# Decode value sums: which TensorE column strip takes which key block, and how many value columns

### What does this kernel compute?

```python
k_past = cache_k[j, page_table].reshape(nb, -1, N_ATT_HEADS, 2, ATT_HD)
v_past = cache_v[j, page_table].reshape(nb, -1, N_ATT_HEADS, 2 * ATT_HD)
o = diff_attn_sample(q, k, v, k_past, v_past, rel_bias, lam)
# in diff_attn_sample
w = diff_weights(jnp.concatenate([lp, ln], axis=-1), lam)
return (jnp.einsum('bhqk,bkhe->bqhe', w[..., :p], v_past)
        + jnp.einsum('bhqk,bkhe->bqhe', w[..., p:], v_new))
```

### What does the change do?

Before, the four column strips of the array (output partitions from 0, 32, 64 and 96) took the two key blocks of a group by the two halves of the value columns: four matmuls of 256 columns for a group, one in each strip. Now key block k of a token goes to strip k % 4 with all 512 columns: two matmuls of 512 columns for a group, in strips 0 and 1 for an even group and in strips 2 and 3 for an odd one. ScalarE's four copies for a token are of 8x512 in place of 8x256, and the 0/1 matrix has 8 columns in place of 16.

```diff
-def quarter(i, half):
-    return 32 * (2 * i + half), slice(half * BLK // 2, (half + 1) * BLK // 2)
+STRIPS = 4
+STRIP = P // STRIPS
+def strip(i):
+    return slice(STRIP * i, STRIP * i + DEC)
...
                 if b_:
-                    pe.wait_ge(dec_sums_kept, 2 * SUB * b_)
-                for half in range(2):
-                    q, v = quarter(0, half)
-                    pe.matmul(o[q:q + 8, v], s[0:DEC, b_, PAGES, :], z[0:DEC, TILES, 2 * AW:3 * AW][:, v],
-                              start=True, stop=False, skip_group_check=True)
+                    pe.wait_ge(dec_sums_kept, STRIPS * b_)
+                pe.matmul(o[strip(0), :], s[0:DEC, b_, PAGES, :], z[0:DEC, TILES, 2 * AW:3 * AW],
+                          start=True, stop=False, skip_group_check=True)
             pe.wait_ge(values_landed[g % len(vpages)], 16 * (g // len(vpages) + 1))
             for i in range(SUB):
-                for half in range(2):
-                    q, v = quarter(i, half)
-                    m = pe.matmul(o[q:q + 8, v], s[:, b_, j * SUB + i, :], vpages[g % len(vpages)][:, i, v],
-                                  start=(j == 0 and i > 0), stop=(j == NG - 1), skip_group_check=True)
+                k = j * SUB + i
+                m = pe.matmul(o[strip(k % STRIPS), :], s[:, b_, k, :], vpages[g % len(vpages)][:, i, :],
+                              start=(0 < k < STRIPS), stop=(k >= PAGES - STRIPS), skip_group_check=True)
             m.then_inc(value_slots_free, 1)
...
                 m = pe.matmul(b[:, 2 * h:2 * h + 2], obs[:, b_, h * P:(h + 1) * P],
-                              parts_sum[:, h * P // (AW // 2), 2 * h:2 * h + 2], start=True, stop=True)
+                              parts_sum[:, 2 * h:2 * h + 2], start=True, stop=True)
...
         def keep(b_):
             act.wait_ge(dec_sums_done, b_ + 1)
-            for i in range(SUB):
-                for half in range(2):
-                    q, v = quarter(i, half)
-                    act.copy(obs[q:q + 8, b_, v], ps[7][q:q + 8, v]).then_inc(dec_sums_kept, 1)
+            for i in range(STRIPS):
+                act.copy(obs[strip(i), b_, :], ps[7][strip(i), :]).then_inc(dec_sums_kept, 1)
```

More of the change, by code:

```diff
@@ L127, in shape_constants @@
     rep = (part[None, :] % DEC == np.arange(DEC)[:, None]).astype(np.float32)
-    small = np.zeros((P, 16 + 16 + DEC + P + 1 + 16), np.float32)
-    for half in range(2):
-        for r in range(8):
-            small[:, 41 + P + 8 * half + r] = (part % 32 == r) & (part // 32 % 2 == half)
+    small = np.zeros((P, 16 + 16 + DEC + P + 1 + 8), np.float32)
+    for r in range(8):
+        small[:, 41 + P + r] = part % 32 == r
     small[:, 40 + P] = part % (P // PG)
@@ L264, in program @@
     rep = sb("rep", [DEC, P])
-    small = sb("small", [P, 16 + 16 + DEC + P + 1 + 16])
-    parts_sum = small[:, 41 + P:41 + P + 16].rearrange("p (a c) -> p a c", a=2)
+    small = sb("small", [P, 16 + 16 + DEC + P + 1 + 8])
+    parts_sum = small[:, 41 + P:41 + P + 8]
     io128 = small[:, 40:40 + P]
@@ L840, in turned @@
         def turned(b_):
-            pe.wait_ge(dec_sums_kept, 2 * SUB * (b_ + 1))
+            pe.wait_ge(dec_sums_kept, STRIPS * (b_ + 1))
             b = vbank()
```

### Where does the old version spend its time?

The page is one execution under the profiler, slowest core; times in us unless marked ns, Lnnn a source line. Parts: engine busy times, 40 slices in busy tenths (PEclk is TensorE's granted clock), DMA queues, the critical chain, the costliest instruction groups (busy, mean ns, idle before and its releaser), DMA issues.

```text
span 3471.9 us, 57975 instructions
## 1 busy us (share of the span) xinstructions
PE 3051.1 (88%) x17950; PEld 2020.8 (58%) x17950; DVE 2645.9 (76%) x5836; ACT 409.0 (12%) x978; POOL 1624.3 (47%) x1447
## 2 busy tenths in 40 slices
PE   6976677899677999999998899898777999999997
PEld 3452233797533666666665784887534666666654
DVE  5997773496999888988777131588999888988777
ACT  1112221111100100000000100112100000000000
POOL 3767650010077666667665000010077655667664
PEclk9985568999889999999999999999899999999998
DMA  5889976124299999999999318233399999999998
GB/s 205 305 277 351 335 274 188 42 69 146 92 361 388 408 410 410 402 410 410 409 410 385 98 73 96 94 104 110 105 402 404 403 410 410 406 409 410 409 410 334
DMA packets 299985, 1021.70 MB, mean 294 GB/s; under 512 B 57806, under 2 KB 59254, under 8 KB 296639
## 3 DMA queue, kind: packets, MB, share of 16 engines
q0 software_dynamic: 188928, 687.95, 51.3%
q1 hardware_dynamic: 84928, 324.07, 24.3%
q10 hardware_dynamic: 25982, 7.72, 2.7%
HBM read 1013.91 MB, written 5.72 MB: 294 GB/s over the span
## 4 chain that ended last, share of the span: by engine, by line
PE 42%; DMA 20%; DVE 19%; issue 12%; POOL 4%; ACT 1%; DVEq 1%; POOLq 0%; SPq 0%; ACTq 0%
PE ps L1046 8%; PE ps L1037 7%; DMA hn<-peer_v_in,area 7%; DMA hn<-peer_u_in,area 6%; PE ps L918 5%; PE ps L760 5%; PE ps L748 5%; PE ps L969 4%; DMA area<-peer_u_in,area 3%; DVE area L1529 3%; DVE area L1538 3%; DVE area L1952 2%; PE ps L957 2%; PE ps L930 2%; POOL area L654 2%
## 5 line engine op out<-in xcount | busy, mean ns | idle before, releaser
L654 POOL DMA_INDIRECT area<-peer_u_in,area x396 | 488.0, 1232 | 895.4 <-DVE area L1952 409.4
L1046 PE MATMUL ps<-area 128*128 128x512 f32 x1600 | 742.1, 607 | 35.4 <-DVE area L1940 34.5
L1037 PE MATMUL ps<-hT,area 128*128 128x256 f32 x3200 | 723.3, 379 | 0.0
L1037 PEld LDWEIGHTS ps<-hT,area 128*128 128x128 f32 x3200 | 608.0, 190 | 168.2 <-issue 95.8
L654 POOL DMA_INDIRECT area<-peer_v_in,area x396 | 458.1, 1157 | 369.2 <-DVE xs L1957 164.8
L1046 PEld LDWEIGHTS ps<-area 128*128 128x128 f32 x1600 | 294.6, 192 | 340.7 <-issue 338.6
L1952 DVE CUSTOM_DVE_ANT_0 area<-area,hn 128x1024 f32<-128x1024 f32 x384 | 456.6, 1225 | 32.6 <-DMA area<-peer_u_in,area 26.4
L957 PEld LDWEIGHTS ps<-area 128*128 128x128 bf16 x6144 | 186.2, 97 | 189.1 <-issue 163.7
L957 PE MATMUL ps<-area 128*128 128x32 bf16 x6144 | 192.5, 177 | 116.4 <-DVE area L1843 114.3
L1957 DVE SCALAR_TENSOR_TENSOR xs<-area,xs 128x1024 f32<-128x1024 f32 x192 | 246.3, 1283 | 42.8 <-DMA area<-peer_v_in,area 28.2
L1957 DVE SCALAR_TENSOR_TENSOR hn<-area,hn 128x1024 f32<-128x1024 f32 x192 | 246.0, 1281 | 40.9 <-DMA area<-peer_v_in,area 36.8
(11 more groups left out here) (270 smaller groups left out, 3537.2 us busy)
## 6 DMA issues: line engine op xcount, KB each, us to landing
area<-peer_v_in SPq DMA_DIRECT2D x256, 512.0 KB
area<-peer_ut_in SPq DMA_DIRECT2D x200, 512.0 KB
area<-wq_in SPq DMA_DIRECT2D x8, 2048.0 KB, 19.1
hn<-peer_ut_in SPq DMA_DIRECT2D x28, 512.0 KB, 3.6
gain<-peer_ut_in SPq DMA_DIRECT2D x28, 512.0 KB, 3.5
area<-w_in_c_in SPq DMA_DIRECT2D x6, 2048.0 KB, 8.1
area<-w_in_a_in SPq DMA_DIRECT2D x5, 2048.0 KB, 11.6
area<-peer_u_in,area POOLq DMA_INDIRECT x396, 9.4
```

Of the source, the lines that this page charges most:

```text
L654: pool.indirect_dma_start(ring[r], None, ins[what + str(l)], bass.IndirectOffsetOnAxis(ap=idx[:, i:i + 1], axis=0)).then_inc(rows_landed[r ...
L1037: m = pe.matmul(ps[c % 2][:, 0:DT * P], us[c][:, k, :], hT[:, k, 0:DT * P], start=(k == 0), stop=(k == KD - 1))
L1046: m = pe.matmul(ps[2 + 2 * t + h][:, :], cT[:, c % 2, t * P:(t + 1) * P], vs[c % 2][:, h * 512:(h + 1) * 512], start=False, stop=False, sk ...
```

### What were the times without the change?

| | before |
|---|---|
| median of 3 runs | 3489.97 us (3482.62 to 3490.02) |
| the profiled execution, own time | 3473.72 us |
| its span | 3471.9 us |
| mean granted TensorE clock | 0.93 of full speed |
| busy: TensorE, VectorE, GpSimd, ScalarE | 88%, 76%, 47%, 12% |
| value sums (`values`, matmuls of 128x256) | from 238.9 to 542 us of the span |

### What was predicted before the run?

Between 239 and 545 us no single engine was the bound, but a looped chain of gather, landing, value sums and slot release. Isolated groups 7 us plus copies 1 us on 3490 us gave 3498 us, range 3484 to 3514.

### Did it help?

Change in run time: +0.25%.

| | before | after |
|---|---|---|
| median of 20 runs each | 3482.98 us (3478.86 to 3490.66) | 3494.60 us (3480.18 to 3501.89) |
| ratio, 95% interval | | 1.0025 (1.0015 to 1.0035) |
| the profiled execution, own time | 3473.72 us | 3497.47 us |
| its span | 3471.9 us | 3495.7 us |
| granted clock, span / 240 to 550 us | 0.930 / 0.62 | 0.936 / 0.71 |

The ratio is +8.7 us on 3483 us; the medians stand 11.6 us apart. Of those 24 us, 14.8 lie in the stage of the value sums: from the first of them to the first matmul of the output projection it takes 328.8 us (241.8 to 570.6) in place of 314.0 us (238.9 to 552.9). The other 9 us lie ahead of the stage and behind it, where the code is the same.

A forecast was written before the change was run, and what follows sets the result against it.

The forecast's parts named there:

- the copies: ScalarE's four copies for a token: from 1.53 us to perhaps 2.3 us, mostly hidden, 1 us in all.
- the longer matmuls: Value sums of isolated groups, two strips with twice the columns: up to 15 us more on the chain, 7 us counted.
- How four column strips work side by side: TensorE's value sums: isolated group 1.04 us at full clock, about 1.9 us at half; two back to back near 1.83 us.
- the new token's own matmul now stands ahead of the first group: Strip 0 at a token's start: first group waits behind this matmul; mostly hidden, within the copies' 1 us in all.
- Of the 29.5 us on the chain: Value sums on the loop of gather, landing, summing, slot free: about 18 us are isolated groups, some 18 of them.
- I count half, 7 us: Value slots freed later often only shorten a queue, DMA engines being 93% busy: half of up to 15 us counts.
- the way to the other side: TensorE: denser work could bring full clock, prompt matmuls up to twice as fast, ending near 3478 us; chance of faster 0.13.

### Why was the prediction right in its total and wrong in its reason?

The forecast was 3498 us, 8 us over the 3490 us that the first three runs of before gave; over twenty runs before takes 3483.0 us, and the change measured 3494.6 us, a ratio of 1.0025 (1.0015 to 1.0035), that is 8.7 us. The total and the sign came out, but one term of the sum, the copies, was far too small, and another, the longer matmuls, came to less than its 7 us wherever the copies were kept short. That the two errors met in a total near +8 us is luck.

Two words are needed. A token boundary is the stretch from the start of a token's copies out of PSUM to the moment at which VectorE takes its added-up strips; sums over boundaries are of the first seven of the eight tokens, in one profiled execution. An isolated group is the value sums of 256 keys with no other group beside them.

**The main cause.** ScalarE copies a decode token's sums out of PSUM in four copies, and these have grown from 8x256 to 8x512, from 1.53 to 2.38 us for a token. The bank is in use until the last copy ends. Before, at the first boundary, a prompt matmul of 2.08 us covered the copies; now the next token's matmuls wait for them (8.7 us in all in place of 1.7 us), the adding up of the strips comes later, and VectorE, which must take its result before it goes on with the keys, waits 13.5 us in place of 5.0 us. The boundaries add up to 50.8 us in place of 43.8 us. With the changed matmuls kept and the copies put back to 8x256 (the upper half of the columns not copied) the kernel took 1.0005 of the time before (0.9993 to 1.0016). With the copies merged into one of 128x512, 0.59 us long and with the whole sum kept, it took 0.9991 (0.9982 to 1.0000). With them cut into sixteen, 3.01 us, it took 1.0045 (1.0032 to 1.0058). From the merged to the cut copies that is 2.42 us more for a token and 18.8 us for the kernel, so about 7.8 us for each us on average: nearly one for one over eight tokens.

**How four column strips work side by side: right.** The prediction said that a group alone would fill two strips in place of four and take 1.04 us at full clock and 1.9 us at half clock, and that two groups back to back would stay near 1.83 us. Measured: 1.03 and 1.88 us for one, and for two in a row 1.04 us at a granted clock of 1.00 and 1.90 us at 0.50. The Trainium skill ("TensorE: Matmul & The Clock Gate", Part 3, Packing small matmuls) says that the array can be addressed in 32x32 tiles and that several matmuls then run in it at the same time. This trace agrees for tiles that lie side by side in the columns, as two groups in four strips take hardly longer than one in two.

**"ScalarE's four copies grow ... to perhaps 2.3 us ... mostly hidden, 1 us in all": the step that failed.** The size was right (2.38 us). That they stay hidden was not: the changed kernel takes some 7 us more with wide copies than with narrow ones (1.0025 against 1.0005), and 11.8 us more than with one short copy (1.0025 against 0.9991). What covered the copies at the first boundary was 2.08 us of one prompt matmul at half clock, against 1.53 us; 2.38 us exceed it. The trace of before has both durations, and the prediction did not set them against each other. The prediction added that the new token's own matmul now stands ahead of the first group. Put into another strip, beside that group, it left the time at 1.0024 (1.0009 to 1.0039), so this part counted for nothing that could be measured.

**"Of the 29.5 us on the chain I take about 18 us to be isolated groups ... I count half, 7 us": the way was right, the net price was not.** The prediction expected up to 15 us more of value sums on the chain of waits, and there they hold 46 us in place of 29.5 us. But half of that as the price is not what the runs show. With narrow copies the changed matmuls cost +1.7 us net, with an interval from -2.4 to +5.6 us; with the token's own matmul moved beside the first group as well it is +0.7 us (-3.1 to +4.5). Value slots did come free later: GpSimd's waits for the value sums to give one back grew from 41.8 to 61.8 us, and were still 47.3 us with the one short copy. Between the boundaries the six kernels with changed matmuls took 230.7 to 235.7 us, against 227.6 and 229.4 us in the two with the matmuls of before, some 5 us more. Against that, the granted clock from 240 to 550 us rose from 0.62 to 0.77 with narrow copies, and a half-filled group at 2.4 GHz takes as long as a full one did at 1.2 GHz. Other matmuls of the stage gained: at a boundary with the clock at 1.00 the prompt's matmul took 1.13 us in place of 2.08 us. The prediction named this as the way to the other side, with 3478 us; it came in part, and ate most of the cost rather than turning it. How much each part is worth in the timed runs isn't separated by them.

**The two halves together.** On the matmuls of before the same wide copies cost +3.5 us (-0.7 to +7.3), though the medians of those runs differ by 1.6 us only; with 256-column groups the adding up still came in time, VectorE waiting 5.3 us in all in place of 5.0 us. Taken in this order the matmuls then add 5.2 us; taken first, with narrow copies, they add 1.7 us and the wide copies 7.0 us. Copies and strips stand in one line at the boundary, so what each adds depends on the other.

The clock belongs to this as well, and two pairs of boundaries with the changed matmuls show it. At a clock of 0.50 the first boundary took 7.54 us with narrow copies and 8.04 us with wide ones, where before it had taken 5.86 us: 0.50 us are the copies', the rest is the token's own matmul and its first group, which are longer at half clock. At 1.00 and 0.98 the seventh took 4.66 and 5.56 us, where before at 0.50 it had taken 5.86 us: 0.90 us are the copies', and the longer matmuls are paid for by the clock. From 0.50 to 0.90 us a token, an estimate from these four boundaries, makes 4 to 7 us for eight tokens, beside the 7.0 us of the timed runs. With changed matmuls and narrow copies the clock was 1.00 over five of the seven boundaries (over two when the token's own matmul was moved as well), and with the wide copies of the change it was between 0.50 and 0.98. But with the one short copy, for which no token's first matmul waits, it was 1.00 over one only and 0.50 over two, and that kernel has the lowest ratio. Whether a longer wait on the copies keeps the clock down isn't settled by these runs: no run held the clock still.

### What carries over to other kernels?

When a change alters the shape of accumulators, cost the copy out of PSUM and what it holds up before the matmuls: compare its length with the work that covers it now, to the tenth of a us, and at both levels of the clock, as the cover shrinks with the faster one (2.08 to 1.13 us here) and the copy does not. Where several strips lie in one bank, one copy over all 128 partitions is the cheap form: here 0.59 us in place of 2.38 us, the only edit that came out at or below the time before. A longer matmul in a stage of half clock may cost little net, as the clock can rise with it: here +1.7 us (-2.4 to +5.6), as long as it didn't lengthen a wait that others stand in.

### What did the runs show of the hardware?

A copy of ScalarE from PSUM costs by its columns and hardly at all by its partitions: 8x128 took 0.252 us, 8x256 0.363 us, 8x512 0.577 us and 128x512 0.586 us. The slope between 256 and 512 columns is 0.214 us, or 0.84 ns a column. The Trainium skill ("ScalarE: Activation LUTs", What ACT_TABLE_LOAD costs) gives for the ACTIVATE instruction one element a cycle and lane at 1.2 GHz, with a slope of 0.833 ns an element. The slope of these copies agrees.

The mean granted clock from 240 to 550 us rose when the value sums filled two strips for longer in place of four for a shorter time: 0.62 before (and 0.62 with only the copies wider), 0.71 to 0.77 in all six kernels with the changed matmuls. TensorE's busy time in that stretch was 201 us before and 213 to 227 us in the six. These are readings of one execution each; no run shows what lifted the clock.
